# First stage by pairs of channel blocks, with the first weight tile loaded one place earlier

### What is the reference?

```python
cond = jax.nn.silu(c)
for i in range(DEPTH):
    mod = (cond @ ada_w[i] + ada_b[i])[:, None, :]
    shift1, scale1, gate1, shift2, scale2, gate2 = jnp.split(mod, 6, axis=-1)
    h = rmsnorm(x, norm1_g[i]) * (1.0 + scale1) + shift1
    if i % N_MIXERS == 0:
        y = diff_attention(h, a_w_qkv[j], ...)      # begins with qkv = h @ w_qkv
    ...
    x = x + gate1 * y
    h = rmsnorm(x, norm2_g[i]) * (1.0 + scale2) + shift2
    x = x + gate2 * swiglu(h, f_w_in[i], f_w_out[i])
...
```

### What does the change do?

Three things are done at the start of layer 0, with the rest untouched. First, the sums over partitions, the modulation, the gains and the operand are made by pairs of channel blocks (`kk` 0 to 3, two blocks each) instead of by halves of four; the sums of each pair go to a bank of their own, the modulated float32 operand of pairs 1 to 3 is made by ScalarE (in `high_0`) instead of VectorE, and the later counts of gains and reductions are shifted to match. Second, weight tile 0 is loaded ahead of modulation tile 8, and the loads, folds and low halves behind it are interleaved in another order; the folds of tiles 13 to 15 run behind the low half of weight tile 5. Third, weight tile 0 runs as four high products, four with the low weights and four with the low operand, each group with its own wait (`first_tile`), and the sums of pairs 2 and 3 run in the middle of weight tile 5 and behind it instead of behind tile 4.

```diff
+PAIR_SUMS = (0, 2, 6, 7)
...
-COLUMN = {g: n for n, g in enumerate(g for g in range(VECTORS) if g not in GATES)}
+COLUMN = {g: n + min(n + 1, 2) for n, g in enumerate(g for g in range(VECTORS) if g not in GATES)}
...
-            for a in range(2, 9):
+            for a in range(2, 8):
                 load_ada(a)
-            for m in range(4):
+            for m, behind in enumerate(((8,), (9,), (10, 11), (12, 13), (14,), (15,))):
                 load_a(m)
-            for a in range(9, 14):
-                load_ada(a)
-            load_a(4)
-            load_ada(14)
-            load_a(5)
-            load_ada(15)
+                for a in behind:
+                    load_ada(a)
             for m in range(6, 24):
                 load_a(m)
...
             def high_0(kk):
 
                 act.wait_ge(raw_x, kk + 1)
-                act.wait_ge(gain_ok, kk // 2 + 1)
+                act.wait_ge(gain_ok, kk + 1)
                 for k in (2 * kk, 2 * kk + 1):
                     last = nc.scalar.activation(h_hi[:, k], hf[:, k], ACT.Identity, scale=gains[:, k:k + 1],
                                                 bias=mod[:, k:k + 1])
                 last.then_inc(h_hi_ok, 1)
+                if kk >= 2:
+                    act.wait_ge(h_lo_ok, kk - 1)
+                if kk:
+                    for k in (2 * kk, 2 * kk + 1):
+                        last = nc.scalar.activation(hf_mod[:, k % 4], hf[:, k], ACT.Identity, scale=gains[:, k:k + 1],
+                                                    bias=mod[:, k:k + 1])
+                    last.then_inc(hf_ok, 1)
...
-            def modulate(h):
-
-                v_.wait_ge(ada_red, h + 1)
...
+            def modulate(kk):
+
+                first = 2 * (kk % 2)
+                v_.wait_ge(ada_red, kk + 1)
+                part = lambda row, at_, per: row[:, at_:at_ + 2 * per].rearrange("p (v q) -> p v q", v=2)
+                ve.tensor_tensor(part(mod, 0, KD)[:, :, 2 * kk:2 * kk + 2], part(bank[PAIR_SUMS[kk]], 0, 4)[:, :, first:first + 2],
+                                 part(vecs, ADAB_V, KD)[:, :, 2 * kk:2 * kk + 2], ALU.add).then_inc(ada_col, 1)
+                v_.wait_ge(ada_col, kk + 1)
+                ve.scalar_tensor_tensor(out=gains[:, 2 * kk:2 * kk + 2], in0=mod[:, KD + 2 * kk:KD + 2 * kk + 2], scalar=1.0,
+                                        in1=vecs[:, N1_V + 2 * kk:N1_V + 2 * kk + 2], op0=ALU.add,
                                         op1=ALU.mult).then_inc(gain_ok, 1)
...
+            def affine_0():
+
+                v_.wait_ge(gain_ok, 1)
+                v_.wait_ge(raw_x, 1)
+                for k in range(2):
+                    last = ve.tensor_scalar(hf_mod[:, k], hf[:, k], gains[:, k:k + 1], mod[:, k:k + 1], ALU.mult, ALU.add)
+                last.then_inc(hf_ok, 1)
+
+            def low_0(kk):
+
+                v_.wait_ge(hf_ok, kk + 1)
+                v_.wait_ge(h_hi_ok, kk + 1)
+                ve.tensor_tensor(h_lo[:, 2 * kk:2 * kk + 2], hf_mod[:, 2 * kk % 4:2 * kk % 4 + 2],
+                                 h_hi[:, 2 * kk:2 * kk + 2].bitcast(F32), ALU.subtract).then_inc(h_lo_ok, 1)
 
             for a in range(8):
                 fold(a)
-            fold(8)
             v_.wait_ge(setup, 2)
             modulate(0)
+            affine_0()
+            modulate(1)
+            low(0)
+            low_0(0)
+            low_0(1)
             low(1)
             low(2)
+            fold(8)
             fold(9)
+            low(3)
             fold(10)
-            low(3)
             fold(11)
+            low(4)
             fold(12)
-            low(4)
-            for a in range(13, 16):
-                fold(a)
             low(5)
+            fold(13)
+            fold(14)
+            fold(15)
             low(SPL)
-            modulate(1)
+            modulate(2)
+            modulate(3)
+            low_0(2)
+            low_0(3)
...
+            def reduce_pair(kk):
+
+                h, first = kk // 2, 2 * (kk % 2)
+                pe.wait_ge(ada_done, 8 * (h + 1))
+                for q in (first, first + 1, 4 + first, 5 + first):
+                    last = mm(bank[PAIR_SUMS[kk]][:, q:q + 1], acc_of(h)[:, q * P:(q + 1) * P], ones[:, 0:1], start=True, stop=True)
+                last.then_inc(ada_red, 1)
+
+            def first_tile():
+
+                each = [(t, k) for t in range(T) for k in range(2)]
+                pe.wait_ge(hi_done, 1)
+                pe.wait_ge(h_hi_ok, 1)
+                for t, k in each:
+                    mm(bank[t][:], h_hi[:, k, t * P:(t + 1) * P], w_hi[:, 0, k], start=k == 0, stop=False)
+                pe.wait_ge(lo_done, 1)
+                for t, k in each:
+                    mm(bank[t][:], h_hi[:, k, t * P:(t + 1) * P], w_lo[:, 0, k], start=False, stop=False)
+                pe.wait_ge(h_lo_ok, 1)
+                for t, k in each:
+                    last = mm(bank[t][:], h_lo[:, k, t * P:(t + 1) * P], w_hi[:, 0, k], start=False, stop=False)
+                last.then_inc(mm_done, 1)
...
-            reduce_vector(0)
-
-            def tile_a(m):
+            reduce_pair(0)
+            reduce_pair(1)
+
+            def tile_a(m, between=None):
 
                 c, u = TILES_A[m]
-                wide(QKV_A + m, u, BANKS_A[c], 0, wait_operand=True)
-
-            for m in range(8):
+                wide(QKV_A + m, u, BANKS_A[c], 0, wait_operand=True, between=between)
+
+            first_tile()
+            for m in range(1, 8):
                 if m == 4:
                     pe.wait_ge(raw_x, 4)
-                tile_a(m)
-                if m == 4:
-                    reduce_vector(1)
+                tile_a(m, between=(lambda: reduce_pair(2)) if m == 5 else None)
+                if m == 5:
+                    reduce_pair(3)
```

More of the change, by code:

```diff
@@ L709, in boundary @@
                 if shift is not None:
-                    act.wait_ge(gain_ok, r + 3)
+                    act.wait_ge(gain_ok, r + 5)
                 part_operand(o, 0, 0, gain, shift)
@@ L1323, in _ @@
             v_.wait_ge(setup, 1)
-            def modulate(h):
-                v_.wait_ge(ada_red, h + 1)
[L1328 to L1333, removed]
-                                        op1=ALU.mult).then_inc(gain_ok, 1)
[L1335 to L1347, removed]
@@ L1884, in _, with wide @@
             mm = nc.tensor.matmul
-            def wide(m, u, b, v, turn=None, wait_operand=False, wait_1=None):
+            def wide(m, u, b, v, turn=None, wait_operand=False, wait_1=None, between=None):
                 if wait_operand:
@@ L1896, in wide @@
                         pe.wait_ge(*wait_1)
+                    if t == 1 and between is not None:
+                        between()
                     o = bank[2 * b + t][:]
```

### Where does the old version spend its time?

One profiled execution on the slowest core, in us unless ns is written; L12 is line 12 of the kernel. 1 busy time (PEld: TensorE's weight loads), 2 busy tenths in 40 slices (PEclk: granted clock), 3 DMA queues, 4 the chain that ended last, 5 costly groups with the idle time before them and its releaser, 6 DMA issues.

```text
span 1033.8 us, 13550 instructions
## 1 busy us (share of the span) xinstructions
PE 986.3 (95%) x5102; PEld 827.2 (80%) x5102; DVE 740.2 (72%) x1053; ACT 542.6 (52%) x875; POOL 68.4 (7%) x126
## 2 busy tenths in 40 slices
PE   2999799999999999999999999999999999999997
PEld 2887577888878787778888886888888779999986
DVE  5988888878877897887665447647753777777643
ACT  4466846544443485575444436575546474444442
POOL 2100222000000411010000002000000010000000
PEclk8999999999999999999999999999999999999999
DMA  9998167998889472449865553856444367656551
GB/s 339 371 371 285 39 204 230 344 321 295 273 304 359 162 250 101 143 127 321 263 203 186 183 184 108 269 160 205 134 142 143 119 190 218 187 177 189 184 184 41
DMA packets 126968, 219.89 MB, mean 213 GB/s; under 512 B 9235, under 2 KB 78088, under 8 KB 126904
## 3 DMA queue, kind: packets, MB, share of 16 engines
q1 hardware_dynamic: 125200, 215.52, 63.4%
q0 software_dynamic: 1088, 2.87, 0.8%
q10 hardware_dynamic: 616, 0.65, 0.2%
HBM read 217.96 MB, written 1.05 MB: 212 GB/s over the span
## 4 chain that ended last, share of the span: by engine, by line
PE 84%; DVE 8%; ACT 4%; issue 2%; DMA 1%; POOL 0%; SPq 0%; POOLq 0%; DVEq 0%; ACTq 0%
PE bank L1900 13%; PE bank L1902 13%; PE bank L1901 13%; PE bank L1913 5%; PE bank L1915 5%; PE bank L1914 5%; PE bank L2504 3%; PE bank L2505 3%; PE bank L2506 3%; DVE w_lo L1156 2%; PE bank L1961 2%; PE bank L1963 2%; PE bank L1962 2%; ACT w_hi L638 1%; DVE ada_acc L1186 1%
## 5 line engine op out<-in xcount | busy, mean ns | idle before, releaser
L1156 DVE TENSOR_TENSOR w_lo<-raw,w_hi 128x1024 fp32r<-128x1024 f32 x312 | 379.1, 1223 | 215.3 <-ACT w_hi L638 214.5
L638 ACT ACTIVATE w_hi<-raw 128x1024 fp32r<-128x1024 f32 x312 | 328.2, 1061 | 338.4 <-PE bank L1902 139.7
L1900 PE MATMUL bank<-w_hi,h_hi 128*128 128x512 f32 x608 | 244.3, 402 | 3.7 <-DVE w_lo L1156 3.7
L1902 PE MATMUL bank<-w_hi,h_lo 128*128 128x512 f32 x608 | 238.3, 392 | 0.0
L1901 PE MATMUL bank<-w_lo,h_hi 128*128 128x512 f32 x608 | 237.9, 391 | 0.0
L1900 PEld LDWEIGHTS bank<-w_hi,h_hi 128*128 128x128 f32 x608 | 114.8, 189 | 28.4 <-issue 6.1
L1902 PEld LDWEIGHTS bank<-w_hi,h_lo 128*128 128x128 f32 x608 | 114.7, 189 | 24.6
L1901 PEld LDWEIGHTS bank<-w_lo,h_hi 128*128 128x128 f32 x608 | 114.9, 189 | 23.6 <-issue 1.0
L2504 PE MATMUL bank<-h_hi,w_hi 128*128 128x256 f32 x320 | 90.8, 284 | 1.1 <-DVE conv_t L1828 1.1
L2505 PE MATMUL bank<-h_hi,w_lo 128*128 128x256 f32 x320 | 90.7, 283 | 0.0
L2506 PE MATMUL bank<-h_lo,w_hi 128*128 128x256 f32 x320 | 90.7, 283 | 0.0
(11 more groups left out here) (328 smaller groups left out, 1372.2 us busy)
## 6 DMA issues: line engine op xcount, KB each, us to landing
raw<-in_f_w_in SPq DMA_DIRECT2D x176, 256.0 KB
ada<-in_ada_w SPq DMA_DIRECT2D x86, 512.0 KB, 5.9
raw<-in_w_in SPq DMA_DIRECT2D x46, 512.0 KB
raw<-in_f_w_out SPq DMA_DIRECT2D x44, 512.0 KB
raw<-in_w_up SPq DMA_DIRECT2D x88, 256.0 KB
raw<-in_a_w_qkv SPq DMA_DIRECT2D x24, 512.0 KB
raw<-in_w_down SPq DMA_DIRECT2D x22, 512.0 KB
raw<-in_b_w_qkv SPq DMA_DIRECT2D x12, 512.0 KB
```

The lines of the kernel that those rows point to most:

```text
L638: nc.scalar.activation(w_hi[:, m % SPL], raw[:, m % RAW], ACT.Copy).then_inc(hi_done, 1)
L1156: ve.tensor_tensor(w_lo[:, m % SPL], raw[:, m % RAW], w_hi[:, m % SPL].bitcast(F32), ALU.subtract).then_inc(lo_done, 1)
L1900: mm(o, hi, w_hi[:, s, k], start=(u == 0 and k == 0), stop=False)
L1902: last = mm(o, lo, w_hi[:, s, k], start=False, stop=(u == 3 and k == 1))
```

### How long did it take before?

| what | before |
|---|---|
| time, median of 3 runs | 1039.75 us (1037.66 to 1041.1) |
| span of the profiled execution | 1033.8 us |
| TensorE matmul busy | 986.3 us (95%) |
| VectorE busy | 740.2 us (72%) |
| ScalarE busy | 542.6 us (52%) |
| low half of a weight tile (VectorE, line 1156) | 1223 ns each |
| high half of a weight tile (ScalarE, line 638) | 1061 ns each |
| fold of a modulation tile (VectorE, line 1186) | 1280 ns each |
| chain that ended last | PE 84%, DVE 8%, ACT 4%, issue 2%, DMA 1% |

### Faster or slower?

About level: a run takes 0.25% more time than it did.

The changed kernel takes 1042.13 us (median of 12 runs, 1039.58 to 1044.93) beside 1039.66 us for the kernel before (median of 12 runs): a ratio of 1.0025, 95% interval 1.0013 to 1.0036, or 1.4 to 3.7 us more.

What follows compares the result with a forecast made beforehand. TensorE runs almost gapless from about 26 us, so the first weight tile's start and the feeding of the next seven decide. Terms -3.4 + 0.4 + 2.6 + 1.3 + 0.3 = +1.2 us gave 1040.8 us, range 1036.6 to 1043.4.

Steps and rivals of the forecast that it cites:

- The early start: Ahead of weight tile 0: fewer first sums and no wait for low weights or low operand let TensorE gain about 3.4 us.
- the first sums: Ahead of tile 0: the change halves them, eight taking about 1.35 us where sixteen took 2.70; they end near 20.6 us.
- The loads do not move with TensorE: Weight loads: they keep their old times despite TensorE's earlier start; the sixth weight tile still arrives near 36.3 us.
- Tile 4's weights: At weight tile 4: TensorE, now early, loses 0.4 us for its weights.
- The last fold ends 1.7 us later: Fold 15, run behind tile 5's split and low half: ends near 42.6 us, where it ended at 40.9.
- TensorE then waits 2.6 us in tile 5: Middle of tile 5: TensorE arrives near 40.0 us and waits 2.6 us for the sums of fold 15.
- The wait for the operand of tile 6: Ahead of tile 6: second sums, modulation and ScalarE's two operands in turn cost 1.3 us; tile 6 starts near 47.1.
- the low weights of tile 7: At tile 7: its low halves add 0.3 us.
- The sum, +1.2 us at tile 8: Net of the early gain and the later waits: -3.4 + 0.4 + 2.6 + 1.3 + 0.3 = +1.2 us.
- the slower side of the range: New wait ahead of one-column sums could repeat the 0.50 clock: some 2.4 us more, 1043.3 us; slower 0.17.
- The loads arriving earlier, the strongest way to faster: Loads come earlier than their old times, so the 3.4 us gain stays: 1036.4 us; faster 0.16.

### Why the prediction held: the mechanism was named, the clock was put outside the sum

The main cause of the measured 1.0025: TensorE starts earlier but cannot be fed earlier, and what feeds it comes later than before. It stands idle 2.19 us in the middle of weight tile 5 for VectorE's last fold, again 1.06 us ahead of tile 6 for its operand, and a granted clock of 0.50 follows, for about 7 us in one trace and 10 in another. In the trace TensorE loses 6.39 us between tiles 0 and 8, against 2.77 us gained at the start, so that tile 8, the ninth, starts 3.62 us late. With TensorE kept busy in the waits by matmuls that nothing uses, the clock stayed at 1.00, the same tile was 1.78 us late and the ratio 1.001 (0.9997 to 1.0023). So of the 3.62 us some 1.8 are the order of the work, and 1.84 the half clock behind the waits. With tile 0 held back by 2.3 us the long wait and the half clock were gone, tile 8 was 1.75 us late, and the ratio 1.0003 (0.9986 to 1.002). The changed kernel taken again was 5.24 us late, ratio 1.0027 (1.0009 to 1.0045).

That the half clock follows the waits is shown by the traces. Of the timed runs, the changed kernel with and without tile 0 held back, on one chip, differ beyond noise (medians 1040.81 and 1042.81 us); that filling the waits saves time is not shown by the times alone, as its interval overlaps that of the changed kernel. The timed differences are smaller than those at tile 8 (2.47 us between the medians, for 3.62), and the one trace of the kernel before is of a short execution; how much of the gap that makes is not shown.

- **The early start, forecast at 3.4 us: 2.77.** The mis-sized term is the first sums. Eight were put at half of the 2.70 us that sixteen had taken; sixteen took 3.58 us in this trace, and the modulation began 1.97 us behind the first sum, where the forecast had the sums end after 1.35. All sixteen still stand ahead of tile 0, which started 0.09 us behind the last of them. Their time goes with the clock: sixteen took 1.84 us at a granted 1.00, about half of 3.58, and the change touches nothing ahead of them, so this shortfall is luck with the clock. In two runs of edited versions (two folds cut short; folds and sums moved) the sixteen took 2.50 and 2.78 us, and tile 0 started 3.58 and 3.57 us earlier than before: the size was right for those sums.
- **The loads do not move with TensorE: right, to the hundredth.** The split of weight tile 5 starts 17.04 us after the first sums in both kernels.
- **Tile 4's weights, forecast to cost 0.4 us of waiting:** no wait in this trace, where tile 0 started later than forecast; 0.36 and 0.52 us in the two runs just named, where it started as early as forecast.
- **The last fold ends 1.7 us later: right.** It was 1.67. That TensorE then waits 2.6 us in tile 5: it waited 2.19, because it came 0.4 us later than forecast. With two folds cut to 8 of 1024 columns the wait was gone, so it is VectorE's work that sets it.
- **The wait for the operand of tile 6, 1.3 us, and for the low weights of tile 7, 0.3 us:** 1.06 us, and 0.46 to 0.49 where the clock stayed up. The size was near; the reason, ScalarE's high and modulated operands one behind the other, holds only where the clock stays up (with the waits filled, ScalarE ended at 46.13 us and the low operand began at 46.16). At half clock the slower sums of pair 3, ahead of the low operand in VectorE's order through their modulation, added 1.1 us: ScalarE was done at 47.57, the low operand began at 48.69.
- **The sum, +1.2 us at tile 8: 0.6 us short for a clock that stays up,** where the run with the waits filled measured +1.78. The 0.63 us missing at the start are about that much; the other terms' errors nearly cancel. The +1.75 with tile 0 held back is no test of this sum: it has neither the early start nor the wait in tile 5.
- **The step that failed is the weight given to the clock.** That the new wait ahead of one-column sums could bring the half clock back was named, at 2.4 us, but only as the slower side of the range. It came in both traced executions of the changed kernel, at 1.84 and 3.46 us over the run with the waits filled. The rows gave the warning: 2.31 us idle and one-column sums had brought 0.50 near 21 us in the kernel before, and the forecast itself put 2.6 us idle and one-column sums into tile 5. A wait that is forecast to have the same shape as one that has already cost the clock belongs into the sum. With it the forecast would have been 1043.3 us; the measured 1042.13 lies between that and the 1040.8 given.
- **The loads arriving earlier, the strongest way to faster:** they did not. (The 1036.4 us put on it lay just outside the stated range, which began at 1036.6.)

The Trainium skill's page TensorE: Matmul & The Clock Gate (section HAM oscillation — how this bites in real kernels) tells of a kernel whose waits for data between bursts of matmuls, some 3 to 5 us each in its drawing, send TensorE back to its lower rate, so that the cost is paid at every such wait. This case's trace agrees in kind, with a shorter wait: 0.50 from 46 us on, behind the wait of 2.19 us that ended at 43.95 us, and 1.00 in the run whose waits were filled.

### What carries over to other kernels?

An earlier start is worth only as much as the slowest feeder behind it allows: look for the next thing that TensorE will need, and for when loads and VectorE deliver it, before counting the gain. Where that feeder does not move, the time saved comes back as one idle stretch in the middle of dense work, and this is worse than the same idle time at the start, where the clock was low in any case: here holding tile 0 back by 2.3 us brought tile 8 forward by 1.87 in the traces, and the median time by 2.00. When a forecast contains a new wait, price the half clock behind it from a stretch of the same trace that already shows one.

### What did the runs show of the hardware?

The granted clock fell behind the waits of 2.2 us, but neither at once nor for one length: in one execution of the changed kernel 1.9 us after the wait's end and until about 52.7 us, in another 0.5 us after it and to about 54 us, and with folds and sums moved (all later sums behind tile 4) 2.7 us after it and only until about 48 us. Behind a wait of 1.08 us alone, with tile 0 held back, it stayed at 1.00.

The clock's column can also be wrong near the start. In the changed kernel's first trace the stretch of tile 0 stands as 1.00 in the windows (24 to 26 us):

```profile
24.00:26.00 2.00, 1.91 (x5) 1.00 1.07 376
```

But four matmuls of tile 0 take 24.23 to 26.07 there, 0.46 us apart, where those of the kernel before were 0.43 us apart at a granted 0.50 and 0.23 at 1.00, and the same kernel taken again shows 0.50 in that stretch. The trace of the first execution has no record of the clock ahead of about 29 us. Durations of equal matmuls are the surer sign. The Trainium skill's page TensorE: Matmul & The Clock Gate (section Seeing it yourself) warns that single clock events of a trace have been seen to be unreliable and asks for a cross-check, there against the total throttled time; this case's trace agrees in that 1.00 stands where the durations show the lower rate.
